# A depthwise convolution block rewritten: tap sums kept in PSUM, two bank pairs, one-pass variance, reordered front

**Profile.** The page is one execution under the profiler, slowest core; times in us unless marked ns, Lnnn a source line. Parts: engine busy times, 40 slices in busy tenths (PEclk is TensorE's granted clock), DMA queues, the critical chain, the costliest instruction groups (busy, mean ns, idle before and its releaser), DMA issues. The chain is left out here.

```text
span 2876.7 us, 30412 instructions
## 1 busy us (share of the span) xinstructions
PE 2395.2 (83%) x10377; PEld 1721.5 (60%) x10377; DVE 2233.8 (78%) x2722; ACT 1448.7 (50%) x1854; POOL 388.4 (14%) x308
## 2 busy tenths in 40 slices
PE   5875631885999999994999978999994999999991
PEld 3332310575888888873444456677764788888880
DVE  2899999635899998875389967687416899998885
ACT  2222322511888888761241134344431888888772
POOL 0464664000000000003002100000000000000002
PEclk9987865985999999997999979999996999999995
DMA  9000000016999999987000010000007899999995
GB/s 319 26 0 0 0 0 7 1 47 219 350 399 399 400 400 400 400 314 285 21 1 1 0 73 16 8 15 8 1 0 266 317 400 400 400 400 400 400 347 190
DMA packets 229093, 548.88 MB, mean 191 GB/s; under 512 B 15161, under 2 KB 31617, under 8 KB 228768
## 3 DMA queue, kind: packets, MB, share of 16 engines
q1 hardware_dynamic: 207472, 495.24, 45.7%
q0 software_dynamic: 13824, 50.34, 4.6%
q10 hardware_dynamic: 7712, 2.20, 0.4%
HBM read 497.42 MB, written 58.20 MB: 193 GB/s over the span
## 5 line engine op out<-in xcount | busy, mean ns | idle before, releaser
L1603 DVE TENSOR_TENSOR m_ring_low<-ring,m_hw 128x1024 fp32r<-128x1024 f32 x768 | 904.8, 1221 | 88.7 <-ACT m_hw L1270 73.1
L1270 ACT ACTIVATE m_hw<-ring 128x1024 fp32r<-128x1024 f32 x768 | 784.8, 1057 | 189.3 <-PE ps L93 102.5
L91 PE MATMUL ps<-m_hw,m_xhl 128*128 128x512 f32 x1024 | 408.9, 399 | 11.5 <-DVE m_xhl L1619 11.3
L92 PE MATMUL ps<-m_ring_low,m_xhl 128*128 128x512 f32 x1024 | 404.1, 395 | 0.0
L93 PE MATMUL ps<-m_hw,m_xhl 128*128 128x512 f32 x1024 | 401.4, 392 | 0.0
L386 DVE SCALAR_TENSOR_TENSOR c_cT<-c_upad,c_taps,c_cT 128x512 f32<-128x512 f32 x304 | 386.6, 1346 | 0.0
L306 PE MATMUL ps<-c_hnT,ring 128*128 128x512 f32 x512 | 237.4, 625 | 108.5 <-DVE c_upad L372 108.5
L306 PEld LDWEIGHTS ps<-c_hnT,ring 128*128 128x128 f32 x512 | 102.6, 202 | 241.9 <-issue 128.4
L91 PEld LDWEIGHTS ps<-m_hw,m_xhl 128*128 128x128 f32 x1024 | 194.0, 189 | 56.9 <-DVE m_xhl L1619 10.4
L745 PE MATMUL ps<-ring 128*128 128x512 f32 x512 | 225.0, 596 | 2.4 <-DVE a_score L951 2.4
L1216 POOL DMA_INDIRECT m_xg<-m_hr_dram,m_toku x64 | 75.6, 1182 | 1117.5 <-PE ps L1376 975.7
(11 more groups left out here) (235 smaller groups left out, 3276.5 us busy)
## 6 DMA issues: line engine op xcount, KB each, us to landing
ring<-in_moe_w_gate_dram SPq DMA_DIRECT2D x64, 2048.0 KB, 18.2
ring<-in_moe_w_up_dram SPq DMA_DIRECT2D x64, 2048.0 KB, 18.7
ring<-in_moe_w_down_dram SPq DMA_DIRECT2D x64, 2048.0 KB, 18.2
y_dram<-m_hr SPq DMA_DIRECT2D x64, 512.0 KB, 15.2
ring<-in_conv_w_in_dram SPq DMA_DIRECT2D x16, 512.0 KB, 7.4
m_hr_dram<-m_hr SPq DMA_DIRECT2D x16, 512.0 KB, 2.7
ring<-in_attn_w_in_dram SPq DMA_DIRECT2D x4, 2048.0 KB, 22.6
y_dram<-in_x_dram SPq DMA_DIRECT2D x15, 512.0 KB, 20.4
```

Of the source, the lines that this page charges most:

```text
L91: pe.matmul(out, a_high, b_high, start=start, stop=False)
L92: pe.matmul(out, a_high, b_low, start=False, stop=False)
L1270: act.activation(hw[:, at % AHEAD, :], src, ACT.Copy).then_inc(high, 1)
L1603: dve.tensor_tensor(lowp(u, q), raw(u, q), hw[:, at % AHEAD, :].bitcast(F32), ALU.subtract).then_inc(low, 1)
```

**Timings so far.**

| | us |
|---|---|
| median of 3 runs (2862.86 to 2895.76) | 2892.79 |
| span of the profiled execution | 2876.7 |
| TensorE busy | 2395.2 |
| VectorE busy | 2233.8 |
| ScalarE busy | 1448.7 |
| GpSimd busy | 388.4 |

**Computes.**

```python
def conformer_conv(h, w_in, b_in, w_dw, b_dw, ln_g, ln_b, w_out, b_out):
    u = h @ w_in + b_in                       # 1024 -> 2 x 1024
    a, gate = jnp.split(u, 2, axis=-1)
    u = a * jax.nn.sigmoid(gate)
    u = lax.conv_general_dilated(             # 31 taps per channel, causal
        u, w_dw[:, None, :], window_strides=(1,), padding=[(CONV_WIDTH - 1, 0)],
        dimension_numbers=('NWC', 'WIO', 'NWC'), feature_group_count=D_MODEL) + b_dw
    u = jax.nn.silu(layer_norm(u, ln_g, ln_b))
    return u @ w_out + b_out

h = x + conformer_conv(rms_norm(x, mix_norm_g[0]), ...)
h = h + hierarchical_moe(rms_norm(h, ...), ...)      # 32 experts, top 2
h = h + dsa_attention(rms_norm(h, ...), ...)
h = h + hierarchical_moe(rms_norm(h, ...), ...)
return rms_norm(h, final_norm_g)
```

**Patch.** VectorE sums its taps into two PSUM banks, 1024 elements in one instruction, each waiting for the one before it. Channel tiles 4 to 7 give ScalarE and GpSimd ten taps instead of eleven. The projection has two pairs of banks, the gate comes first, and the two gating multiplies of the next channel tile stand in the middle and at the end of the taps of this one. The squares are of the values before the mean is subtracted; the variance is the mean square less the squared mean. Normalisation, SiLU and split go by tiles of 128 tokens. In front, the first token tile is loaded and turned ahead of the small vectors, a tile's scaling stands ahead of the evacuation of the tile before it, and the last four turns lie between the matmuls of unit 0. The semaphore declarations are left out of the diff.

```diff
+        mean2 = tapped[0]
         rstd = upad[:, 0, 0:S]
+        mean_r = scratch[:, :, :].rearrange("p a n -> p (a n)")
         bout = upad[:, 1, 0:D]
...
-        SIDE_TAPS = 11
...
+        SIDE = [11] * 4 + [10] * 4
+        ADDS = [sum(SIDE[:f]) - f for f in range(KT + 1)]
...
-            return 2 * (n % 3), 2 * (n % 3) + 1
-        MEAN, VAR, OUT = (6, 7), (0, 1), ((2, 3), (4, 5))
+            return 2 * (n % 2), 2 * (n % 2) + 1
+        ACC, MEAN, VAR, OUT = (4, 5), (6, 7), (0, 1), ((2, 3), (4, 5))
+        acc = ps[:, ACC[0]:ACC[1] + 1, :].rearrange("p b n -> p (b n)")
+        def turn_ps(i):
+            return ps[:, 4 + 2 * (i % 2):6 + 2 * (i % 2), :].rearrange("p b (k c) -> p (b k) c", c=P)
...
-            for i in range(T):
+            def load_x(i):
                 sp.dma_start(h[:, i, :], g.dram["x"][0, i * P:(i + 1) * P, :]).then_inc(x_loaded[i], 16)
+            load_x(0)
+            for row, src in ((V_MIX, g.dram["mix_norm_g"]), (V_FFN, g.dram["ffn_norm_g"]), (V_BIN, g.dram["conv_b_in"]), (V_BDW, g.dram["conv_b_dw"]),
+                             (V_LNG, g.dram["conv_ln_g"]), (V_LNB, g.dram["conv_ln_b"])):
+                n = src.shape[0] * src.shape[1] // P
+                sp.dma_start(vrows[row:row + n, :], src.rearrange("l (r c) -> (l r) c", c=P)).then_inc(vec_loaded, 16)
+            sp.dma_start(wrows, g.dram["conv_w_dw"][0]).then_inc(vec_loaded, 16)
+            for i in range(1, T):
+                load_x(i)
...
@@ -180,8 +198,8 @@
             pool.wait_ge(vec_ready, 2)
             pool.memset(upad[:, :, 0:PAD], 0.0).then_inc(padded, 1)
             for f in range(KT):
-                for j in range(1, SIDE_TAPS):
-                    n = (SIDE_TAPS - 1) * f + j - 1
+                for j in range(1, SIDE[f]):
+                    n = ADDS[f] + j - 1
                     pool.wait_ge(tap_ready, n + f + 2)
                     if n >= 1:
                         pool.wait_ge(part_step, n)
...
         def _(act):
-            for row, src in ((V_MIX, g.dram["mix_norm_g"]), (V_FFN, g.dram["ffn_norm_g"]), (V_BIN, g.dram["conv_b_in"]), (V_BDW, g.dram["conv_b_dw"]),
-                             (V_LNG, g.dram["conv_ln_g"]), (V_LNB, g.dram["conv_ln_b"])):
-                n = src.shape[0] * src.shape[1] // P
...
-                act.wait_ge(unit_done, n + 1)
+                act.wait_ge(gate_done, n + 1)
...
+                n = ADDS[f] + j - 1
...
-                for j in range(SIDE_TAPS):
+                for j in range(SIDE[f]):
                     tap(f, j)
-                    if f + 1 < KT and j in (SIDE_TAPS // 2, SIDE_TAPS - 1):
-                        sigmoid(2 * f + (2 if j < SIDE_TAPS - 1 else 3))
-            for n in range(NU):
-                f, half = n % KT, n // KT
-                act.wait_ge(centred, n + 1)
-                act.activation(hnT[:, f, half * HALF:(half + 1) * HALF], cT[:, f, half * HALF:(half + 1) * HALF],
-                               ACT.Square).then_inc(sq_ready, 1)
+                    if f + 1 < KT and j in (SIDE[f] // 2 - 1, SIDE[f] - 1):
+                        sigmoid(2 * f + (2 if j < SIDE[f] - 1 else 3))
+                    if f == KT - 1 and j >= 2 and j - 2 < KT - 1:
+                        act.activation(hnT[:, j - 2, :], cT[:, j - 2, :], ACT.Square).then_inc(sq_ready, 1)
+            act.wait_ge(conv_done, KT)
+            act.activation(hnT[:, KT - 1, :], cT[:, KT - 1, :], ACT.Square).then_inc(sq_ready, 1)
+            act.wait_ge(summed, KT)
+            for half in range(2):
+                act.activation(mean2[:, half * HALF:(half + 1) * HALF], ps[:, MEAN[half], :], ACT.Square).then_inc(mean_sq, 1)
             for half in range(2):
                 cols = slice(half * HALF, (half + 1) * HALF)
                 act.wait_ge(var_eps, half + 1)
                 act.activation(rstd[:, cols], rstd[:, cols], ACT.Sqrt).then_inc(dev, 1)
+            for i in range(T):
+                cols = slice(i * P, (i + 1) * P)
+                act.wait_ge(scaled, i + 1)
                 for f in range(KT):
-                    act.wait_ge(scaled, half * KT + f + 1)
                     act.activation(cT[:, f, cols], cT[:, f, cols], ACT.Silu, scale=vecs[:, V_LNG + f:V_LNG + f + 1],
                                    bias=vecs[:, V_LNB + f:V_LNB + f + 1]).then_inc(activated, 1)
-                    act.wait_ge(activated, half * KT + f + 1)
-                    act.activation(c_high[:, f, cols], cT[:, f, cols], ACT.Copy).then_inc(act_high, 1)
+                act.wait_ge(activated, KT * (i + 1))
+                act.activation(c_high[:, :, cols], cT[:, :, cols], ACT.Copy).then_inc(act_high, 1)
             for i in range(T):
                 act.wait_ge(h_ready, i + 1)
+                if i == 0:
+                    act.wait_ge(act_high, T)
                 act.wait_ge(squared, T + i)
                 act.activation(sq, h[:, i, :], ACT.Square, accum_out=g.ssum[:, i:i + 1]).then_inc(squared, 1)
...
-            for i in range(T):
+            def turn(i):
                 pe.wait_ge(hr_ready, i + 1)
                 if i >= 2:
                     pe.wait_ge(hnT_ready, i - 1)
-                tps = ps[:, 2 * (i % 2):2 * (i % 2) + 2, :].rearrange("p b (k c) -> p (b k) c", c=P)
                 for k in range(KT):
-                    last = pe.transpose(tps[:, k, :], hr[:, i % 2, k * P:(k + 1) * P], ident[:, :])
+                    last = pe.transpose(turn_ps(i)[:, k, :], hr[:, i % 2, k * P:(k + 1) * P], ident[:, :])
                 last.then_inc(turned, 1)
...
+            pe.wait_ge(made, 3)
+            turn(0)
+            pe.wait_ge(vec_loaded, 16 * 7)
...
+            last.then_inc(vec_turned, 1)
+            for i in range(1, T // 2):
+                turn(i)
             def mean_of(f):
@@ -288,6 +310,15 @@
                     last = pe.matmul(ps[:, MEAN[half], :], g.mean_w[:, :], cT[:, f, half * HALF:(half + 1) * HALF],
                                      start=(f == 0), stop=(f == KT - 1))
                 last.then_inc(summed, 1)
+            def mean_square_of(f):
+                pe.wait_ge(sq_ready, f + 1)
+                for half in range(2):
+                    last = pe.matmul(ps[:, VAR[half], :], g.mean_w[:, :], hnT[:, f, half * HALF:(half + 1) * HALF],
+                                     start=(f == 0), stop=(f == KT - 1))
+                    if f == KT - 1:
+                        last.then_inc(var_done, 1)
...
                     pe.wait_ge(hnT_ready, 4 * (half + 1))
-                    pe.wait_ge(hnT_ready, 4 + 2 * n + 2 if n < 2 else T)
-                if n == 2:
-                    pe.wait_ge(hnT_ready, T)
-                if n >= 3:
-                    pe.wait_ge(u_ready, n - 2)
-                for s in range(2):
+                if n >= 2:
+                    pe.wait_ge(u_ready, n - 1)
+                for s in (1, 0):
                     for k in range(KT):
                         last = pe.matmul(ps[:, banks(n)[s], :], w_in[:, f, s, k, :], hnT[:, k, half * HALF:(half + 1) * HALF],
                                          start=(k == 0), stop=(k == KT - 1))
-                last.then_inc(unit_done, 1)
+                        if n == 0 and k % 4 == 3:
+                            if k == KT - 1:
+                                last.then_inc(gate_done if s else unit_done, 1)
+                            turn(T // 2 + 2 * (1 - s) + k // 4)
+                    if n > 0:
+                        last.then_inc(gate_done if s else unit_done, 1)
                 if half == 1 and f >= 2:
                     mean_of(f - 2)
             mean_of(KT - 2)
+            pe.wait_ge(u_ready, NU)
+            for f in range(KT - 1):
+                mean_square_of(f)
             mean_of(KT - 1)
-            for n in range(NU):
-                f, half = n % KT, n // KT
-                pe.wait_ge(sq_ready, n + 1)
-                last = pe.matmul(ps[:, VAR[half], :], g.mean_w[:, :], hnT[:, f, half * HALF:(half + 1) * HALF],
-                                 start=(f == 0), stop=(f == KT - 1))
-                if f == KT - 1:
-                    last.then_inc(var_done, 1)
+            mean_square_of(KT - 1)
             pe.wait_ge(w_low, KT)
             for i in range(T):
-                pe.wait_ge(act_low, KT * (i // (T // 2) + 1))
+                pe.wait_ge(act_low, i + 1)
                 if i >= 2:
                     pe.wait_ge(h_ready, i - 1)
                 for b in range(2):
@@ -342,79 +372,97 @@
             def after(n):
                 dve.wait_ge(step, n)
-            dve.wait_ge(vec_turned, 2)
-            dve.tensor_copy(vecs[:, :], ps[:, 6, 0:V_ROWS]).then_inc(vec_ready, 1)
-            dve.tensor_copy(taps[:, :, 0:CW], ps[:, 7, 0:32 * KT].rearrange("p (f j) -> p f j", f=KT)[:, :, 0:CW]).then_inc(vec_ready, 1)
-            dve.wait_ge(vec_ready, 2)
             gcol = vecs[:, V_MIX:V_MIX + KT]
             def evacuate(i):
                 dve.wait_ge(turned, i + 1)
```

(127 more changed lines are left out.)

**Forecast.** VectorE was taken to bound the block in its tap phase. From 2893 us, 179 for the tap phase, 20 for the front and 10 for the tail were subtracted, giving 2684; predicted 2685 us, range 2645 to 2735.

**Effect.** Run time went down by 7.5%.

The changed kernel took 2662.31 us (median of 4 runs, 2653.63 to 2670.71) against 2887.09 us for the kernel before in the same comparison. The ratio is 0.9249 with a 95% interval of 0.9209 to 0.9289: 225 us less.

A forecast was written before the change was run, and what follows sets the result against it.

The forecast's parts named there:

- The cause: Tap phase: VectorE's taps and GpSimd's adds, each with two SBUF operands, exclude each other; a running sum in PSUM ends it.
- The size of the tap phase: First tap to last add: eight channel tiles of 29.3 us VectorE work make 235 us instead of 414, 179 less.
- The second bound: Tap phase: GpSimd's ten adds at 2.79 us take 28 us a channel tile, not far behind VectorE's 29.3.
- The front: Before the first tap: no wait for the vectors and overlapped turns start it near 62 us, not 82.3; 20 less.
- The tail: Last add to output projection: centring leaves and squares move ahead, so 22 us instead of 32, 10 less.
- The total: Whole kernel: 2893 less 179 (tap phase), 20 (front) and 10 (tail) gives 2684 us.

**Why the prediction was right.**

The prediction was 2685 us with a range of 2645 to 2735, and a gain of 208 us; 2662 was measured, a gain of 225. The point was 23 us too high; direction and range held. The main cause of the gain is that the running sum left SBUF, so that VectorE's taps and GpSimd's adds no longer hold each other up: the tap phase fell from 414 to 237 us. Step by step:

- **The cause.** It said that VectorE's taps and GpSimd's adds, each with two operands in SBUF, shut each other out, and that a running sum in PSUM ends this. That is the main cause of the measured gain. In the kernel before, 15 half taps took 10.01 us with GpSimd idle and 12 took 24.82 us while it added. After the change the taps cost 1.32 us whether GpSimd adds or not. With the sum alone put back into SBUF the kernel took 2816.7 us and the tap phase 393 us; with GpSimd's adds then cut to one column the taps were as fast in SBUF as in PSUM, ten in 13.17 us for 13.21, though TensorE and ScalarE worked on; and the sum alone moved to PSUM in the kernel before gave 2708.9 us against 2880.6. The Trainium skill, SBUF — State Buffer, section "Who interferes with whom", states that a VectorE instruction with two SBUF inputs contends with a GpSimd instruction that reads SBUF, and that one with at most one SBUF input outside the two-port modes does not. The traces agree with both halves (2.07 us on average against 0.67 for a half tap; 1.32 us a 1024-wide tap with one SBUF operand beside a running GpSimd).
- **The size of the tap phase.** It said 235 us, from 1.3 us a tap, 1.23 for the closing add and 1.4 for the gating multiplies; 237.2 was measured, with 1.32, 1.22 and 1.5. The saving of 179 came out as 177.
- **The second bound.** It named GpSimd at up to 28 us a channel tile. Freed from VectorE, GpSimd does ten adds in 24.9 us, and VectorE waits 0.7 us for it in all. The prediction left out TensorE, which is nearer: 219 of 237 us busy after the change. Within the phase the trace has no wait of VectorE for it, so it does not cost anything yet, but it was in the trace before: two projection units of 13.7 us each and 1.7 us for the mean are 29.1 us a channel tile, as much as VectorE's 29.1.
- **The front.** It said 20 us less, a first tap near 62; 16.5 less, at 65.8, was measured. This is the term that was sized too high. The steady turns did become quick, from 4.14 us a token tile to 2.42. But two units still stand in front of the first tap. The second takes 13.7 us, at a granted clock of 1.00. The first takes 19.2 us with the last four turns within it; its first quarter ran at a mean granted clock of 0.68 and took 5.37 us, where each later quarter took 3.60. And the first scaling still starts at 17.2 us, where it was 20.9: VectorE waits 11.3 us for the first square root, which stands on ScalarE behind the second tile's square, and that tile's load is now issued behind the seven small vectors: ScalarE waits 8.7 us for it and squares the tile at 14.3, where before it did so at 6.4.
- **The tail.** It said 22 us from the last add to the output projection, 10 less; 19.7 was measured, 12.5 less.
- **The total.** The stages of the two profiled executions add up to 208 us, as much as was forecast. That the sum is so close is partly luck: the phase (2 us) and the front (3.5) gave less than their terms, the tail 2.5 more, and the output projection and the rest of the kernel, put at nothing, gave -1.1 and 3.5. The remaining 17 us of the measured 225 lie in the spread of executions: the changed kernel's are at 2654 and at 2670 us with mean granted clocks of 0.945 and 0.936, and the profiled one is an upper one, 8 us above the median; the profiled execution before is some 8 us below its own. That part was not argued ahead, and its cause isn't settled beyond this.

The rows of the front after the change, VectorE's timeline, to read the wait at its start and the cadence of the evacuations:

```profile
17.03 0.16 DVE L386 RECIPROCAL c_rinv<-c_rms 128x1 f32<-128x1 f32 x1 [11.26 <-ACT c_rms L227]
...
24.23 1.22 DVE L379 TENSOR_TENSOR c_hnT<-ps,vecs 128x1024 f32<-128x1024 f32 x1
...
26.64 1.22 DVE L379 TENSOR_TENSOR c_hnT<-ps,vecs 128x1024 f32<-128x1024 f32 x1
...
49.63 1.22 DVE L379 TENSOR_TENSOR c_hnT<-ps,vecs 128x1024 f32<-128x1024 f32 x1 [3.08 <-PE ps L293]
```

The two evacuations at 24.23 and 26.64, the second and the third, are 2.41 us apart. The last is at 49.63, because the turns that feed it wait their turn between the matmuls of the first unit. The second unit then keeps VectorE idle for 13.50 us, as the first row of the result's timeline shows.

And windows of TensorE in the front (its busy time is the first after the length, its granted clock the number in front of the last two). The first is in the kernel before, between the last evacuation and the first gating multiply; the next three are after the change, the first quarter of the first unit, the rest of that unit with the four turns, and the second unit:

```profile
54.00:67.90 13.90, 13.90 (x34) 6.24 (x33) 0.01 (x1) 0.69 (x1) 0.00 (x0) 1.00 1.07 390
```

```profile
30.40:35.70 5.30, 5.28 (x9) 2.23 (x10) 0.92 (x2) 1.21 (x3) 0.00 (x0) 0.68 1.20 290
35.70:49.60 13.90, 13.89 (x57) 7.77 (x55) 5.63 (x9) 2.38 (x4) 0.00 (x0) 1.00 1.16 290
50.90:64.60 13.70, 13.69 (x32) 6.19 (x33) 0.61 (x1) 0.69 (x1) 0.00 (x0) 1.00 1.07 426
```

In the first window TensorE is busy all the time with projection matmuls, about one unit of them, at a granted clock of 1.00, which is the 2.4 GHz level.

**What to carry to other kernels.**

When VectorE and GpSimd work side by side, look whether one VectorE instruction has two durations: a fast one while GpSimd is idle and a slow one while it is busy. If it has two SBUF operands, putting one of them into PSUM takes it off what it shares with GpSimd; here that alone gave 172 us, and doubling the width of the taps then gave nothing (1.32 us a tap either way). Before sizing such a gain, add up each other engine's work per tile at the full clock, for the next bound may lie just below the new time, as TensorE's does here.

**What the runs showed of the hardware.**

- The exclusion costs both sides, and its price depends on the length of the taps. GpSimd's 128x1024 add takes 2.36 us beside taps that sum in PSUM, 2.65 among taps of 512 in SBUF (0.67 us each with GpSimd idle), 3.16 among taps of 1024 in SBUF (1.32 us each without GpSimd's work). With wide taps in SBUF GpSimd completes an add every 3.29 us, and VectorE one tap in the same time. Full exclusion of one tap and one add would need, by an estimate from these rows, 2.49, the period of the adds beside PSUM taps, plus 1.32, or 3.81. So some of the pair overlaps. The Trainium skill, SBUF — State Buffer, section "SBUF: two separate sides", calls the pair an exclusive lock, held for the whole instruction; the measured 3.29 is shorter by about half a microsecond than the 3.81 estimated for that rule, and where the overlap sits was not tried.
- A VectorE instruction of scalar operands only (x times tap plus bias, 128x1024) takes 0.81 us from SBUF to SBUF and 1.35 into PSUM. The Trainium skill, VectorE: DVE Perf Modes, section "Why PSUM operands drop a tier", says that a PSUM operand holds fp32 at the basic rate, which agrees. The move to PSUM thus cost 0.54 us in each of the eight channel tiles, 4 us, against the 177 that it helped to win.
- The lower clock cost TensorE time that VectorE hid. The kernel before and the same kernel with only the sum moved to PSUM have the same 473 recorded matmuls in their tap phases. Spread over 414 us they took 220.8 us at a mean granted clock of 0.76; within 244 us, with fewer idle gaps, they took 204.4 at 0.95. The 16 us cost the kernel before nothing, as VectorE was busy 413 of its 414 us. The row of the second, to set beside the one of the kernel before:

```profile
85.80:329.40 243.60, 204.40 (x473) 88.95 (x471) 231.32 (x342) 115.11 (x110) 203.58 (x87) 0.95 0.00 0
```
